# GLA: the low-rank gate inputs made with the first head and kept for the other three

## The edit

The low-rank product and its copy run only in the five units of the first head. The copies go to `xdteS`, a tile of the first layer, and stay there: units x and 0 in rows 0 to 15, units 1 and 2 in rows 32 to 47, unit 3 in rows 64 to 79; the matmuls write the same rows of PSUM. The head's second matrix is loaded three times, into rows 0, 32 and 64, so that both operands of `f2proj` stand in the same rows. In heads two to four `f2proj` takes the place of the low-rank product at the head of the unit, ahead of the gate projection and the scores, and the low-rank weights are not loaded.

```diff
+    def gla_low(self, n):
+        p, o = {"x": (0, 0), 0: (0, 144), 1: (32, 0), 2: (32, 512), 3: (64, 0)}[self.gu[n][1]]
+        return slice(p, p + 16), self.xdteS[p:p + 16, o:o + self.gla_unit(n)[4]]
...
-                        l=wv(half + 6144, 8, 16), g2=self.wbuf[0:16, half + 6272:half + 6400], o=o)
+                        l=wv(half + 6144, 8, 16), g2=self.wbuf[:, half + 6272:half + 6400], o=o)
...
# GpSimd, load(h)
-                cols(W["l"], 3072, 16)
-                gp.e.dma_start(out=W["g2"], in_=I["wg2"][:, h * 128:(h + 1) * 128]).then_inc(*self.dmadone(sem, h))
+                if h == 0:
+                    cols(W["l"], 3072, 16)
+                for p in (0, 32, 64):
+                    gp.e.dma_start(out=W["g2"][p:p + 16, :], in_=I["wg2"][:, h * 128:(h + 1) * 128]).then_inc(*self.dmadone(sem, h))
...
# TensorE, fproj(n)
-            if gla:
+            if gla and h:
+                f2proj(n)
+            elif gla:
+                rows = self.gla_low(n)[0]
                 for k in range(8):
-                    i = pe.e.matmul(bank(0)[0:16, 0:w], lhsT=W["l"][:, k, :], rhs=hb[:, k, c0:c0 + w], start=k == 0, stop=k == 7)
+                    i = pe.e.matmul(bank(0)[rows, 0:w], lhsT=W["l"][:, k, :], rhs=hb[:, k, c0:c0 + w], start=k == 0, stop=k == 7)
                 i.then_inc(*put("gl_pl", n))
...
# TensorE, f2proj(n)
-            pe.wait_ge(*got("gl_lr", n))
-            pe.e.matmul(bank(0)[:, 0:w], lhsT=self.gla_weights(h)["g2"], rhs=self.g_LRB[0:16, 0:w], start=True,
+            rows, low = self.gla_low(n)
+            pe.wait_ge(*got("gl_lr", n % 5))
+            pe.e.matmul(bank(0)[:, 0:w], lhsT=self.gla_weights(h)["g2"][rows, :], rhs=low, start=True,
                         stop=True).then_inc(*put("gl_pf", n))
...
# TensorE, the loop over the units, behind the scores
-            if gla:
+            if live and n < 5:
                 f2proj(n)
...
# ScalarE, lowrank(n)
             act.wait_ge(*got("gl_pl", n))
-            if n:
-                act.wait_ge(*got("gl_pf", n - 1))
-            act.e.copy(out=self.g_LRB[0:16, 0:w], in_=bank(0)[0:16, 0:w]).then_inc(*put("gl_lr", n))
+            act.e.copy(out=low, in_=bank(0)[rows, 0:w]).then_inc(*put("gl_lr", n))
...
# ScalarE, the loop over the units
-            if gla:
+            if n < 5:
                 lowrank(n)
-            elif live:
+            elif live and not gla:
                 forget(n)
```

More of the change, by code:

```diff
@@ L2427, in gla_layout @@
         self.g_SB = [B(5632 + 256 * i, 256) for i in range(4)]
-        self.g_LRB = B(6656, 512)
         self.g_VM = [B(7168, 512), B(7680, 512)]
```

## The program it belongs to

```python
u = h @ p['w_in_odd'][j]
qg, kg, vg, gg, lrg, qh, fh, ih, gh = jnp.split(u, ODD_SPLIT, axis=-1)
log_f = jax.nn.log_sigmoid((lrg @ p['gla_wg2'][j] + p['gla_bg2'][j]).astype(F32)) / GLA_GATE_NORM
o_g, gla_new = _run_segments(_gla_chunked, segs,
    (gla_h(qg * GLA_DK ** -0.5, GLA_DK), gla_h(kg, GLA_DK), gla_h(vg, GLA_DV), gla_h(log_f, GLA_DK)), s_gla)
o_g = _rms_norm(o_g, p['gla_norm_g'][j]) * jax.nn.silu(gla_h(gg, GLA_DV).astype(F32))
# _gla_chunked, per chunk of 64 (128 in the kernel), with b the running sum of log_f:
scores = jnp.einsum('nbthk,nbshk->nbhts', qv * jnp.exp(b - b_ref), kv * jnp.exp(b_ref - b))
o = jnp.einsum('bthk,bhkv->bthv', q_c, s)
s = s * jnp.exp(bl_c)[..., None] + jnp.einsum('bshk,bshv->bhkv', k_c, v_c)
```

## The kernel as it stood

| | before |
|---|---|
| time, median of 3 | 3601.02 us (3598.81 to 3681.07) |
| the profiled execution | 3599.6 us, span of its slowest core 3598.0 us |
| spans of the cores | 3583.6 to 3598.0 us |
| granted TensorE clock, mean of a core | 0.864 to 0.871 |
| busy: TensorE, VectorE, ScalarE, GpSimd | 77%, 54%, 41%, 37% |
| GLA heads 1 to 4 on core 3 | 1762 to 2232 us, four stretches of 117 to 119 us |
| TensorE busy in them | 97.62, 101.27, 100.33, 100.98 us |
| granted clock in them | 0.86, 0.90, 0.93, 0.91 |
| chain that ended last, by engine | PE 51%, DVE 15%, ACT 13%, issue 10%, POOL 8%, DMA 2% |

### Profiler output for the unedited kernel

One profiled execution on the slowest core, in us unless ns is written; L12 is line 12 of the kernel. 1 busy time (PEld: TensorE's weight loads), 2 busy tenths in 40 slices (PEclk: granted clock), 3 DMA queues, 4 the chain that ended last, 5 costly groups with the idle time before them and its releaser, 6 DMA issues.

```text
span 3598.0 us, 49839 instructions; the slowest of 8 cores (3583.6 to 3598.0 us)
## 1 busy us (share of the span) xinstructions
PE 2779.8 (77%) x15647; PEld 1435.7 (40%) x15647; DVE 1929.1 (54%) x3096; ACT 1490.3 (41%) x2764; POOL 1342.9 (37%) x1528
## 2 busy tenths in 40 slices
PE   4567766754664799999788888777777776999996
PEld 3333333322222344444344444444444442444443
DVE  4477657755665654444545555445444455543446
ACT  3354445434334621113554444444445456211135
POOL 1133433344333134443245344454445441333330
PEclk7588778877877899999888999878888878999998
DMA  7100320022100213532232222222222211121202
GB/s 151 20 8 7 35 31 1 1 36 27 15 8 6 52 30 73 104 71 45 44 75 34 48 66 53 38 42 37 43 37 43 37 28 33 24 45 26 47 1 100
DMA packets 223287, 145.79 MB, mean 41 GB/s; under 512 B 107108, under 2 KB 202152, under 8 KB 223032
## 3 DMA queue, kind: packets, MB, share of 16 engines
q0 software_dynamic: 141008, 70.97, 15.6%
q1 hardware_dynamic: 82024, 71.63, 6.7%
HBM read 177.30 MB, written 36.24 MB: 59 GB/s over the span
## 4 chain that ended last, share of the span: by engine, by line
PE 51%; DVE 15%; ACT 13%; issue 10%; POOL 8%; DMA 2%; DVEq 0%; ACTq 0%; POOLq 0%; SPq 0%
PE ps L161 26%; PE ps L2719 3%; PE ps L2858 3%; DVE arenaF L1863 2%; PE ps L2189 2%; DVE arenaF L2334 2%; PE ps L2220 2%; PE ps L1433 2%; PE ps L2744 2%; POOL arenaB L2601 2%; PE ps L1599 1%; ACT hb L713 1%; PE ps L2838 1%; DVE arenaF L1942 1%; POOL arenaB L2613 1%
## 5 line engine op out<-in xcount | busy, mean ns | idle before, releaser
L161 PE MATMUL ps<-hb,wbuf 128*128 128x512 bf16 (+1 forms) x2560 | 500.8, 353 | 37.5 <-ACT arenaF L843 36.4
L161 PE MATMUL ps<-arenaB,wbuf 128*128 128x512 bf16 (+1 forms) x2560 | 499.9, 353 | 29.7 <-DVE h L890 17.9
L764 POOL TENSOR_TENSOR arenaB<-arenaF 128x512 bf16<-128x512 f32 (+1 forms) x320 | 301.4, 946 | 578.2 <-ACT arenaF L843 501.0
L890 DVE TENSOR_TENSOR h<-h,ps 128x512 f32<-128x512 f32 (+1 forms) x480 | 286.2, 611 | 356.9 <-PE ps L161 355.6
L843 ACT ACTIVATE arenaF<-ps 128x512 f32<-128x512 f32 (+1 forms) x320 | 170.4, 535 | 724.0 <-PE ps L161 722.0
L161 PEld LDWEIGHTS ps<-hb,wbuf 128*128 128x128 bf16 x2560 | 235.7, 99 | 291.1 <-issue 55.9
L161 PEld LDWEIGHTS ps<-arenaB,wbuf 128*128 128x128 bf16 x2560 | 234.9, 99 | 282.5 <-issue 48.0
L2858 PE MATMUL ps<-arenaB,wbuf 128*128 128x512 bf16 (+1 forms) x640 | 179.7, 402 | 47.0 <-DVE arenaB L3233 21.4
L1863 DVE SCALAR_TENSOR_TENSOR arenaF<-arenaF,dcol_s 128x512 f32<-128x512 f32 (+2 forms) x216 | 147.8, 698 | 55.9 <-ACT arenaF L1676 41.3
L3262 DVE TENSOR_TENSOR h<-h,ps 128x512 f32<-128x512 f32 (+2 forms) x210 | 135.0, 672 | 74.6 <-PE ps L2858 73.1
L1374 POOL TENSOR_TENSOR arenaB<-arenaF,extraF 128x512 bf16<-128x512 f32 (+1 forms) x96 | 104.5, 1105 | 168.5 <-ACT arenaF L1715 116.4
(11 more groups left out here) (325 smaller groups left out, 5603.4 us busy)
## 6 DMA issues: line engine op xcount, KB each, us to landing
wbuf<-w POOLq DMA_DIRECT2D x32, 1024.0 KB, 11.3
wbuf<-w_in_o POOLq DMA_DIRECT2D x40, 256.0 KB, 5.7
wbuf<-w_in_e POOLq DMA_DIRECT2D x36, 256.0 KB, 4.9
arenaF<-xp SPq DMA_DIRECT2D x16, 512.0 KB, 6.6
arenaF<-st_ssd SPq DMA_DIRECT2D x32, 256.0 KB, 4.4
ssd_s<-arenaF SPq DMA_DIRECT2D x32, 256.0 KB, 2.8
arenaF<-st_gla SPq DMA_DIRECT2D x4, 2048.0 KB, 8.5
gla_s<-arenaF SPq DMA_DIRECT2D x4, 2048.0 KB, 12.5
```

The source lines that it names most:

```text
L161: return pe.e.matmul(out, lhsT=lhsT, rhs=rhs, start=start, stop=stop)
L764: gp.e.tensor_tensor(out=ab[:, fc, 0:w], in0=self.m_r[:, fc, 0:w], in1=self.m_r[:, fc, 0:w], op=ALU.mult).then_inc(*put("ml_a", q, fc))
L890: i = dve.e.tensor_tensor(out=hv, in0=hv, in1=po, op=ALU.add)
```

## Measured

Change in run time: -0.19%.

The changed kernel takes 3594.14 us (median of 20 runs) against 3602.99 us (20 runs of the kernel before beside them): ratio 0.9981, 95% interval 0.9973 to 0.9990, about 6.8 us less. The medians are of all 20 runs, some of them in a slower state of the chip in which the cores of a die show a lower granted clock, and the ratio compares the fast runs alone (medians 3593.2 and 3600.4 us).

A forecast was written before the change was run, and what follows sets the result against it. The prediction took TensorE to end the scores' wait only in j=1, an earlier unit's norm elsewhere. Gains of 4.5 us there and 3.75 us from the second product, 8 to 9 us of 3601, gave 3592 us, range 3577 to 3604.

The forecast's parts named there:

- The term of 3 x 1.5 = 4.5 us: In j=1 of heads two to four, dropping the low-rank product frees about 1.5 us before the scores, once per head.
- the way to the other side: Less busy TensorE loses granted clock: one slower gate block per unit, 15 x 1.56 = 23 us, less 9 gained, gives 3615 us.

## Looking back

### Why the prediction was right

**The main cause.** In the unit j=1 of each GLA head, and only there, TensorE itself was the last thing that the scores waited for. Dropping the eight low-rank matmuls from that unit cut the wait by 1.51, 1.36 and 1.51 us in heads two to four, 4.4 us together; the measured gain is 6.8 us (ratio 0.9981). With the matmuls put back in every unit but j=1 these waits stayed short and the ratio was 0.9987 (0.9976 to 0.9998); with them put back in j=1 alone, and the copies and weight loads still dropped, the waits grew to 4.67 us and the ratio was 1.0012 (1.0002 to 1.0022). Three of the fifteen dropped products carry all that the waits gained.

**Why the other products were worth nothing.** The prediction said that elsewhere the norm of an earlier unit (ScalarE, GpSimd, VectorE) ends the wait and that a shorter TensorE only waits longer. In the other units the wait is 5.70 to 5.77 us before and after, the same to 0.01 us, and TensorE's idle time in front of the scores rose instead, in j=2 of the third head from 2.05 to 3.55 us. Of the 24.7 us of TensorE time that went, 4.4 us came out of the waits. The profile of before showed it: the short unit's output was ready about 1.5 us before the scores in j=1, while in j=2 VectorE finished after TensorE had run out of work. The term of 3 x 1.5 = 4.5 us was right.

**The term that was mis-sized.** For the second product, moved out of the stretch behind the scores, the prediction counted 0.25 us in each of 15 units, 3.75 us. In j=1 and j=2 the stretch from the scores to the sums did not move by more than 0.01 us: ScalarE begins the last step of the forget gate 0.85 us earlier (j=1 of head three, 1.80 in place of 2.65 us after the scores begin), but VectorE's masks and adds hold the running sum to 3.71 us in both kernels. In the other units the product's place is worth 0.14 to 0.41 us at the same clock, an estimate of 2.3 us in three heads, by a single run in which it was moved back alone.

**What was left out of the sum.** The granted clock, which the prediction had only as the way to the other side. The work stretches of heads two to four did not fall by those 2.3 us but grew by 2.2 us in all, so the lower clock took some 4.5 us there by this estimate, where the prediction's way to the other side had 23 us; 2.89 us lie in one unit whose clock fell from 0.86 to 0.75. That the dropped work is behind it is likely but not shown unit by unit: with the dropped matmuls put back as filler in the waits of twelve units these heads took 356.2 instead of 358.8 us. The Trainium skill ("TensorE: Matmul & The Clock Gate", section "HAM oscillation — how this bites in real kernels") describes waits between bursts of matmuls that throw TensorE back to its half clock. The trace agrees in part: in j=2 of the third head the four transposes take 0.58 us behind an idle time of 3.55 us in the changed kernel, and 0.38 us behind one of 1.73 us with the filler; but in j=2 of the second head they take 0.38 us behind the same 3.55 us. Over all cores the transposes were slowed in 40 of 96 places in the changed kernel, in 16 with the filler, and in 2 in the kernel before, whose idle times were longer than with the filler (2.05 us in j=2). So the idle time alone does not set the clock.

**What stays open, and what was luck.** The gain of the wait is settled, the total is not. In the mean of the eight cores the profiled span fell by 4.6 us: 3.4 us in heads two to four (2.2 us on the median core; three cores were 3 us slower than the rest before), 1.7 us in the HGRN2 heads, which the change doesn't touch, and 0.3 us in the first head, whose TensorE work is the same, against 0.7 us more in what runs ahead of and behind them. With the matmuls put back in the waits the HGRN2 heads alone took 5.9 us more than in the changed kernel (711.4 against 705.5 us), as much as the gain itself. That the whole came to 6.8 us, near the 8 to 9 us that were forecast, is partly luck: the second product gave less than was counted, the clock took part of the gain, and stretches without a change happened to run faster. What sets these was not settled. A delay of 2.06 us at the end of the first head brought the slow unit of head four back on six cores and removed it on two.

### What to carry to other kernels

Work removed from the busiest engine counts only in the places where that engine ends the wait: go through the units one by one, compare when the engine would be ready with when the other operand is ready, and add up the differences, as here 1.5 us in three units of fifteen. Bound the gain by that other operand, not by the engine's time. And where an engine with a throttled clock is given longer waits, look for part of the gain lost to slower work behind them, as here, where the waits gave 4.4 us and the heads became only 2.2 us shorter; leaving harmless work in the waits was worth 2.6 us in these heads, though not in the kernel's total.

### What the hardware showed

- The same work took different times, along with the clock. In one execution of the kernel with the product back in j=1, the eight HGRN2 heads, with the same instructions on every core, took from 702.8 us (granted clock 0.831) to 711.9 us (0.823) by core; with the matmuls put back in the other units they took 711.4 to 711.5 us on all eight cores (0.821), and in the changed kernel 705.4 to 705.6 us. So a change of a few microseconds in one stage can be hidden or doubled by a later stage. The Trainium skill ("TensorE: Matmul & The Clock Gate", section "What's actually happening") says that the number of matmuls at the low clock at a kernel's start varies from run to run with the phase of the clock gate. The spread between the cores of one run, late in the kernel, is of the same kind, but no run here shows that this phase is its cause.
- The granted clock had a third level in one place: in the run with the delayed norm the records of two cores show 0.81 beside 0.50 and 1.00, between 2677 and 2840 us, and these are the two cores whose HGRN2 heads took 713.6 and 712.3 us. All other records of these runs have the two levels alone.
- The second product cost the same with its 16 rows at rows 0, 32 or 64: 384 to 386 ns for 512 columns on all eight cores, in heads two to four of the changed kernel. One core's view (231 ns is the form of 144 columns):

```profile
L2714 PE MATMUL ps<-xdteS,wbuf x15: 231/384/385, 1889.4 to 2224.4; 16*128 16x512 bf16 x12, 16*128 16x144 bf16 x3
```
